# Two query tiles of a stick-breaking attention handled as one group, from scores to turned weights

## The diff under test

Query tiles 0 and 1 become one group with 384 columns per head (see `Z_COL`). A pair has three groups, (3), (2) and (0, 1), instead of four units. As three is odd, the pair of banks that a group uses now depends on the pair of heads too. The elementwise operations take a group at once, with 768 elements per partition for the last; scans and copies to `wt_b` stay one per tile. The orders on all engines are rewritten: the group's scores stand directly behind the turns of tile 2; its sums stand before the scaling of k on VectorE and its difference behind it; its exponential opens the next step on ScalarE; its turns come in the next step. In the drain the group's VectorE work stands before the reading of output block 4.

```diff
@@ -485,10 +485,13 @@
         qn, kn, vtok = [scr[:, 0], scr[:, 1]], [scr[:, 2], scr[:, 3]], [scr[:, 4], scr[:, 5]]
         sq_b, rstd_b, vT_b = scr[:, 6], scr[:, 7], scr[:, 8]
         wt_b = scr2[:, 0:8].rearrange("p (h i) t -> p h i t", h=2)
-        e_b = [scr2[:, 8 + 2 * j:10 + 2 * j] for j in range(ST)]
+        GROUPS = [(3,), (2,), (0, 1)]
+        NG = len(GROUPS)
+        Z_COL = [0, P, 0, 0]
+        Z_WIDTH = [sum(P * (j + 1) for j in js) for js in GROUPS]
+        SCANS = [2 * sum(len(js) for js in GROUPS[:n + 1]) for n in range(NG)]
+        e_b = [scr2[:, 8 + 2 * n:10 + 2 * n] for n in range(NG)]
         z_bank = [ps_zt[:, 0:2], ps_zt[:, 2:4]]
-        Z_SIDE = [0, 1, 1, 0]
-        Z_ORDER = [3, 2, 0, 1]
         att_unit = Unit("att", M_HEADS, DH, sq_b, rstd_b)
         att_turn = Turn("att_v", ps_o)
         first_sq, first_stat = [sq_b, scr[:, 9]], [ps_s[:], ps_o[:]]
@@ -502,38 +505,44 @@
         ohi_ready, olo_ready = ev("ohi_ready"), ev("olo_ready")
 
 
-        def unit(a, j, add=0):
-            return a.of(ST, Z_ORDER.index(j) + add)
-
-        def att_z(pe, a, j):
-            w = P * (j + 1)
-            if Z_ORDER.index(j) == 0:
+        def unit(a, n, add=0):
+            return a.of(NG, n + add)
+
+        def z_side(a, n):
+
+            return z_bank[(a.rep + n) % 2]
+
+        def att_z(pe, a, n):
+
+            if n == 0:
                 pe.wait_ge(qk_ready, a.of(2, 2))
-            if Z_ORDER.index(j) == 1 and a.rep == 0:
+            if n == 1 and a.rep == 0:
                 pe.wait_ge(au_ready, 3)
-            if Z_ORDER.index(j) >= 2 or a.rep:
-                pe.wait_ge(wt_second, unit(a, j, -1))
-                pe.wait_ge(wt_first, unit(a, j, -1))
+            if n >= 2 or a.rep:
+                pe.wait_ge(wt_second, unit(a, n, -1))
+                pe.wait_ge(wt_first, unit(a, n, -1))
             pe.sem_inc(pe_passed, 1)
+            for j in GROUPS[n]:
+                w = P * (j + 1)
+                for h in range(2):
+                    rows = slice(DH * h, DH * h + DH)
+                    for c in range(0, P, DH):
+                        ins = nc.tensor.matmul(z_side(a, n)[c:c + DH, h, Z_COL[j]:Z_COL[j] + w],
+                                               qn[a.rep % 2][rows, P * j + c:P * j + c + DH],
+                                               kn[a.rep % 2][rows, 0:w], start=True, stop=True, skip_group_check=True)
+            ins.then_inc(z_ready, 1)
+
+        def att_wt(pe, a, n):
+            pe.wait_ge(wexp_ready, unit(a, n, 1))
             for h in range(2):
-                rows = slice(DH * h, DH * h + DH)
-                for c in range(0, P, DH):
-                    ins = nc.tensor.matmul(z_bank[Z_SIDE[j]][c:c + DH, h, 0:w],
-                                           qn[a.rep % 2][rows, P * j + c:P * j + c + DH],
-                                           kn[a.rep % 2][rows, 0:w], start=True, stop=True, skip_group_check=True)
-            ins.then_inc(z_ready, 1)
-
-        def att_wt(pe, a, j):
-            pe.wait_ge(wexp_ready, unit(a, j, 1))
-            for h in range(2):
-                for i in range(j + 1):
-                    ins = nc.tensor.transpose(z_bank[Z_SIDE[j]][:, h, P * i:P * i + P], e_b[j][:, h, P * i:P * i + P],
+                for i in range(Z_WIDTH[n] // P):
+                    ins = nc.tensor.transpose(z_side(a, n)[:, h, P * i:P * i + P], e_b[n][:, h, P * i:P * i + P],
                                               mats[:, M_ID])
             ins.then_inc(wt_turned, 1)
 
         def att_pv(pe, b):
-            pe.wait_ge(wt_second, b.of(ST, ST))
-            pe.wait_ge(wt_first, b.of(ST, ST))
+            pe.wait_ge(wt_second, b.of(NG, NG))
+            pe.wait_ge(wt_first, b.of(NG, NG))
             pe.wait_ge(att_turn.done, b.of(1, 1))
             for i in range(ST):
                 for h in range(2):
@@ -667,24 +676,22 @@
             def ready(e, k, term):
                 e.wait_ge(olo_ready, k + 1)
 
-            att_z(pe, a, 3)
+            att_z(pe, a, 0)
             cut_pe(pe, T, 2, 0, ready, (au_ready, 3 * PAIRS - 1))
-            att_wt(pe, b, 1)
+            att_wt(pe, b, 2)
             cut_pe(pe, T, 3, 0, ready, (au_ready, 3 * PAIRS))
-            att_z(pe, a, 2)
+            att_z(pe, a, 1)
             att_pv(pe, b)
             cut_pe(pe, T, 3, 1, ready)
-            att_wt(pe, a, 3)
+            att_wt(pe, a, 0)
             cut_pe(pe, T, 4, 0, ready)
-            att_z(pe, a, 0)
-            att_wt(pe, a, 2)
+            att_z(pe, a, 2)
+            att_wt(pe, a, 1)
             att_turn.pe(pe, a, vT_b, (au_ready, a.of(3, 3)), (olo_ready, a.v))
             cut_pe(pe, T, 4, 1, ready)
-            att_z(pe, a, 1)
             cut_pe(pe, T, 5, 0, ready)
-            att_wt(pe, a, 0)
             whole_pe(pe, T, 0, [0, 1, 2], ready)
-            att_wt(pe, a, 1)
+            att_wt(pe, a, 2)
             whole_pe(pe, T, 0, [3, 4, 5], ready)
             att_pv(pe, a)
             whole_pe(pe, T, 1, [0, 1, 2, 3, 4, 5], ready)
...
         def att_drain_dve(dve, a, b):
             T = T_ATT_O
             att_u_dve(dve, a, 2, vT_b)
-            att_second_dve(dve, b, 1)
-            att_unit_dve(dve, a, 3)
+            att_second_dve(dve, b, 2)
+            att_unit_dve(dve, a, 0)
             cut_dve(dve, T, 2)
-            att_unit_dve(dve, a, 2)
-            att_second_dve(dve, a, 3)
+            att_unit_dve(dve, a, 1)
+            att_second_dve(dve, a, 0)
             att_olo_dve(dve, b)
             cut_dve(dve, T, 3)
-            att_second_dve(dve, a, 2)
+            att_second_dve(dve, a, 1)
             dve.wait_ge(pv_ready, a.of(1, -1))
             att_turn.dve(dve, a, vtok[a.rep % 2])
-            att_unit_dve(dve, a, 0)
+            att_unit_dve(dve, a, 2)
             cut_dve(dve, T, 4)
-            att_unit_dve(dve, a, 1)
-            att_second_dve(dve, a, 0)
             cut_dve(dve, T, 5)
-            att_second_dve(dve, a, 1)
+            att_second_dve(dve, a, 2)
             att_olo_dve(dve, a)
 
...
-            if a and a.rep: att_z(pe, a, 3)
+            if a and a.rep: att_z(pe, a, 0)
             k1 = KT // 2 if a.rep else 3
-            if g: gemm(pe, t, t.rep, h_rhs, ALL[:k1], True, False, None, free(0))
-            if a and not a.rep: att_z(pe, a, 3)
-            if b: att_wt(pe, b, 1)
-            if g: gemm(pe, t, t.rep, h_rhs, ALL[k1:], False, True)
+            gemm(pe, t, t.rep, h_rhs, ALL[:k1], True, False, None, free(0))
+            if a and not a.rep: att_z(pe, a, 0)
+            if b: att_wt(pe, b, 2)
+            gemm(pe, t, t.rep, h_rhs, ALL[k1:], False, True)
+            if a: att_z(pe, a, 1)
+            if b: att_pv(pe, b)
+            gemm(pe, t + 1, t.rep + 1, h_rhs, H1, True, False, None, free(1))
+            if a: att_wt(pe, a, 0)
+            att_unit.pe_stat(pe, g.map(2))
+            gemm(pe, t + 1, t.rep + 1, h_rhs, H2, False, True)
+            if a: att_wt(pe, a, 1)
             if a: att_z(pe, a, 2)
-            if b: att_pv(pe, b)
-            if g: gemm(pe, t + 1, t.rep + 1, h_rhs, H1, True, False, None, free(1))
-            if a: att_wt(pe, a, 3)
-            if g: att_unit.pe_stat(pe, g.map(2))
-            if g: gemm(pe, t + 1, t.rep + 1, h_rhs, H2, False, True)
-            if a: att_wt(pe, a, 2)
-            if a: att_z(pe, a, 0)
             if a: att_turn.pe(pe, a, vT_b, (au_ready, a.of(3, 3)), (olo_ready, a.v) if a.rep else None)
-            if g: gemm(pe, t + 2, t.rep, h_rhs, H1, True, False, None, free(2))
-            if g: att_unit.pe_stat(pe, g.map(2, 1))
-            if a: att_z(pe, a, 1)
-            if a: att_wt(pe, a, 0)
-            if g: gemm(pe, t + 2, t.rep, h_rhs, H2, False, True)
-
-
...
+            if b: att_wexp_act(act, b, 2)
             if a:
-                att_abs_act(act, a, 3)
-                att_exp_act(act, a, 3)
-            if b: att_wexp_act(act, b, 1)
-            if a: att_ln_act(act, a, 3)
+                att_abs_act(act, a, 0)
+                att_exp_act(act, a, 0)
+                att_ln_act(act, a, 0)
             if a and a.rep: split_hi(act, t + 1)
-            if b: att_first_act(act, b, 1)
+            if b: att_first_act(act, b, 2)
+            if a:
+                att_abs_act(act, a, 1)
+                att_exp_act(act, a, 1)
+                att_ln_act(act, a, 1)
+            if a: att_wexp_act(act, a, 0)
+            if b: att_ohi_act(act, b)
+            act.wait_ge(au_ready, t.of(1, 1))
+            att_unit.act_square(act, g.map(2), qn[g.rep % 2])
+            split_hi(act, t + 2)
+            if a: att_first_act(act, a, 0)
+            if a: att_wexp_act(act, a, 1)
+            att_unit.act_rstd(act, g.map(2), qk_ready, g.of(2))
+            act.wait_ge(au_ready, t.of(1, 2))
+            att_unit.act_square(act, g.map(2, 1), kn[g.rep % 2])
+            if a: att_first_act(act, a, 1)
             if a:
                 att_abs_act(act, a, 2)
                 att_exp_act(act, a, 2)
```

(174 more changed lines are left out.)

## What the kernel has to compute

```python
def stick_breaking_attention(q, k, v):
    """q, k, v: (B, H, S, dh). A[t,s] = beta[t,s] * prod_{s<j<t} (1 - beta[t,j]), s < t."""
    seq = q.shape[2]
    scale = 1.0 / math.sqrt(q.shape[-1])
    outs = []
    for t0 in range(0, seq, Q_BLOCK):
        t1 = t0 + Q_BLOCK
        z = jnp.einsum('bhqd,bhkd->bhqk', q[:, :, t0:t1], k[:, :, :t1]).astype(jnp.float32) * scale
        causal = jnp.arange(t1)[None, :] < (t0 + jnp.arange(Q_BLOCK))[:, None]
        log_stay = jnp.where(causal, jax.nn.log_sigmoid(-z), 0.0)
        log_between = lax.cumsum(log_stay, axis=3, reverse=True) - log_stay
        weights = jnp.where(causal, jnp.exp(jax.nn.log_sigmoid(z) + log_between), 0.0)
        outs.append(jnp.einsum('bhqk,bhkd->bhqd', weights.astype(v.dtype), v[:, :, :t1]))
    return jnp.concatenate(outs, axis=2)

def stick_breaking_mixer(h, w_qkv, q_gain, k_gain, w_o):
    ...
    qkv = h @ w_qkv
    q, k, v = jnp.split(qkv, 3, axis=-1)
    q = rmsnorm(q.reshape(bsz, seq, SB_HEADS, SB_HEAD_DIM), q_gain)
    k = rmsnorm(k.reshape(bsz, seq, SB_HEADS, SB_HEAD_DIM), k_gain)
    ...
    return o @ w_o
```

## The kernel as it stood

| what | value |
|---|---|
| time, median of 3 | 1777.39 us |
| the profiled execution's own time | 1777.86 us |
| its span in the profile | 1776.1 us |
| TensorE (PE) busy | 1756.8 us (99%) |
| VectorE (DVE) busy | 1033.7 us (58%) |
| ScalarE (ACT) busy | 887.7 us (50%) |
| GpSimd (POOL) busy | 900.3 us (51%) |
| granted TensorE clock | 1.00 in each 50 us from 0 to 400 |

### One profiled run, no edit

One profiled execution on the slowest core, in us unless ns is written; L12 is line 12 of the kernel. 1 busy time (PEld: TensorE's weight loads), 2 busy tenths in 40 slices (PEclk: granted clock), 3 DMA queues, 4 the chain that ended last, 5 costly groups with the idle time before them and its releaser, 6 DMA issues.

```text
span 1776.1 us, 28765 instructions
## 1 busy us (share of the span) xinstructions
PE 1756.8 (99%) x9800; PEld 1363.4 (77%) x9800; DVE 1033.7 (58%) x1654; ACT 887.7 (50%) x1374; POOL 900.3 (51%) x1087
## 2 busy tenths in 40 slices
PE   8999999999999999999999999999999999999999
PEld 5666678888888888888778888888776777777777
DVE  6777667621564369898776314643646565746462
ACT  6777754422343356767454223433466565556561
POOL 5333336665676534444266656666544436444443
PEclk9999999999999999999999999999999999999999
DMA  5111214433443222222245334532222222222212
GB/s 189 60 60 47 71 60 164 168 111 101 144 171 112 94 95 72 73 71 72 72 142 172 125 96 140 169 127 95 83 73 69 71 64 84 84 72 72 72 60 95
DMA packets 49636, 176.41 MB, mean 99 GB/s; under 512 B 5632, under 2 KB 5760, under 8 KB 49536
## 3 DMA queue, kind: packets, MB, share of 16 engines
q1 hardware_dynamic: 42192, 148.36, 25.3%
q10 hardware_dynamic: 7344, 26.74, 4.3%
HBM read 172.98 MB, written 2.10 MB: 99 GB/s over the span
## 4 chain that ended last, share of the span: by engine, by line
PE 88%; DVE 6%; ACT 4%; issue 2%; POOL 1%; DMA 0%; SPq 0%; ACTq 0%; DVEq 0%; POOLq 0%
PE ps_g L250 19%; PE ps_g L257 18%; PE ps_g L254 18%; PE ps_zt L254 7%; PE ps_zt L250 7%; PE ps_zt L257 7%; PE ps_s L1997 1%; PE ps_zt L530 1%; PE ps_s L423 1%; PE ps_o L540 1%; PE ps_zt L2052 1%; PE ps_o L2070 1%; PE ps_zt L1351 1%; PE ps_zt L521 1%; DVE h_lo L310 1%
## 5 line engine op out<-in xcount | busy, mean ns | idle before, releaser
L230 POOL TENSOR_TENSOR w_lo<-raw,w_hi 128x256 fp32r<-128x256 f32 x936 | 774.4, 858 | 717.8 <-ACT w_hi L222 716.7
L222 ACT ACTIVATE w_hi<-raw 128x1024 fp32r<-128x1024 f32 x272 | 286.7, 1054 | 332.3 <-PE ps_zt L257 243.5
L250 PE MATMUL ps_g<-h_hi,w_hi 128*128 128x512 f32 x1208 | 328.4, 407 | 0.6 <-DVE scr L2235 0.6
L257 PE MATMUL ps_g<-h_hi,w_lo 128*128 128x512 f32 x1208 | 308.3, 390 | 1.7 <-POOL w_lo L230 1.7
L254 PE MATMUL ps_g<-h_lo,w_hi 128*128 128x512 f32 x1208 | 308.2, 390 | 0.0
L250 PEld LDWEIGHTS ps_g<-h_hi,w_hi 128*128 128x128 f32 x1208 | 219.8, 188 | 67.8 <-issue 25.9
L257 PEld LDWEIGHTS ps_g<-h_hi,w_lo 128*128 128x128 f32 x1208 | 226.4, 188 | 51.2 <-POOL w_lo L230 3.3
L254 PEld LDWEIGHTS ps_g<-h_lo,w_hi 128*128 128x128 f32 x1208 | 226.8, 188 | 49.1 <-issue 0.2
L367 DVE TENSOR_TENSOR scr<-ps_zt,scr 128x512 f32<-128x512 f32 x32 | 22.1, 692 | 251.5 <-PE ps_zt L257 251.5
L1195 ACT ACTIVATE scr<-ps_g 128x512 f32<-128x512 f32 x64 | 38.3, 599 | 188.1 <-PE ps_g L257 188.1
L254 PE MATMUL ps_zt<-a_lo,w_hi 128*128 128x512 f32 x512 | 126.4, 389 | 0.0
(11 more groups left out here) (250 smaller groups left out, 2381.4 us busy)
## 6 DMA issues: line engine op xcount, KB each, us to landing
raw<-weights SPq DMA_DIRECT2D x271, 512.0 KB, 3.5
scr<-ada_weights ACTq DMA_DIRECT2D x48, 512.0 KB, 4.5
x<-x_tiles SPq DMA_DIRECT2D x8, 256.0 KB, 5.7
y<-x SPq DMA_DIRECT2D x8, 256.0 KB, 3.1
scr<-csil_dram ACTq DMA_DIRECT2D x2, 512.0 KB, 5.0
lvmask<-level_masks SPq DMA_DIRECT2D x1, 960.0 KB, 9.2
raw<-weights ACTq DMA_DIRECT2D x1, 512.0 KB, 4.5
mats<-squares SPq DMA_DIRECT2D x1, 448.0 KB, 7.5
```

The costliest lines, as they stand in the source:

```text
L222: nc.scalar.activation(w_hi[:, t.rep % 2], raw[:, raw_slot(t)], ACT.Copy).then_inc(whi_ready, 1)
L230: ins = nc.gpsimd.tensor_tensor(w_lo[:, t.rep % 2, ks], raw[:, raw_slot(t), ks], w_hi[:, t.rep % 2, ks].bitcast(F32), ALU.subtract)
L250: nc.tensor.matmul(bank[:], w_hi[:, t.rep % 2, kk], rhs(k)[0], start=(first and n == 0), stop=False)
L257: ins = nc.tensor.matmul(bank[:], w_lo[:, t.rep % 2, kk], rhs(k)[0], start=False, stop=(last and n == len(kts) - 1))
```

## A guess before measuring

It took TensorE, almost never idle in the first attention, as the bound, so only its waits count. 1777.4 - 2.2 (steps) + 1.1 (drain) = 1776.3 us, range 1774.2 to 1778.6.

## On the chip

Change in run time: +0.51%.

The kernel with the group takes 1787.76 us (median of 5 runs, 1786.19 to 1789.41) against 1777.47 us before: ratio 1.0051, interval 1.0040 to 1.0062. It is slower by 10.3 us between the medians, 9 us by the ratio, all of it before 270 us.

A forecast was written before the change was run, and what follows sets the result against it.

The forecast's parts named there:

- 2.2 us gained in the pipeline steps: First attention: six pairs of heads at 0.36 us each, from a vanished TensorE wait and one less switch.
- 1.1 us lost in the drain: Drain: TensorE wants block 4's bank at about 245.6, but the grouped chain ends near 246.0, before VectorE's 0.68 us read.
- 0.28 us of waiting in front of the turns: Previous pair's tile 1: turns wait for their exponential, once per pair, six times; the change removes this wait.
- 0.08 us for one switch less: Each pair on TensorE: one less switch between gemm and scores gives perhaps 0.08 us more.
- The failed step: k's scaling, behind all four scans on VectorE, ends near 112.2, before TensorE wants the next scores at 112.4.
- The named way to a slower time: Scans slowed beside GpSimd's subtractions: each pair waits 0.8 us, with the drain 1782 us; slower had chance 0.09.

The follow-up runs named there:

- the later split: Kernel after the change with only ScalarE's order changed: split of the next q weights behind the rstd of k; 1776.16 us, ratio 0.9991 to the kernel before.

## Review

### Why the prediction was wrong

The prediction said 1776.3 us, between 1774.2 and 1778.6, with 2.2 us gained in the pipeline steps and 1.1 us lost in the drain. Measured were 1787.76 us against 1777.47 us before, ratio 1.0051.

**The main cause.** The group puts all four scans of tiles 0 and 1 in a row in front of VectorE's scaling of k, and they fall exactly on GpSimd's subtraction for the weight split. Beside it the four scans take 3.41 us instead of 1.91, and the scaling 1.14 instead of 0.75 us. TensorE's next scores need that scaling and wait: 1.42 to 1.53 us of idle time in front of them, seven times, and a step takes 27.94 us instead of 27.03 us. With nothing changed but ScalarE's order, so that GpSimd starts about 3 us later, the scans took 1.91 us, the scaling ended 0.52 us before the scores started, the step took 26.39 us and the kernel 1776.16 us. The stretch of 1.89 us less that slack of 0.52 us is the wait of 1.4 us. With GpSimd left where it was and the scaling put between tile 0's and tile 1's scans (and the previous group's exponential one place later on ScalarE), the scans stayed stretched, but the step took 26.71 us and the kernel 1779.76 us. So the wait needs both, the stretch and the place behind all four scans. Of the loss of 10.3 us in the traces the steps, with the stretch that leads up to them, have 6.4 us, and the drain has 3.9 us.

**The gain in the steps was right, and too small.** The prediction read 0.28 us of waiting in front of the turns of the previous pair's last tile, and 0.08 us for one switch less. The wait did vanish: these turns start 0.92 us after the gemm piece before them instead of 1.20 us. With the other waits out of the way a step is 26.39 us, which is 0.64 us less than before, not 0.36 us. The term that was too small is the joining of the blocks, put at 0.08 us. From start to start, the scores of tiles 0 and 1 take 0.81 us as one block against 0.38 and 0.59 us as two, their turns 0.58 us against 0.42 and 0.19 us, and the way from the statistics matmul into the gemm piece 1.79 us against 1.97 us: 0.37 us together.

**The failed step: durations taken from rows with GpSimd idle.** The prediction had k's scaling end 0.2 us before TensorE wants it, and so put this wait at nothing in its sum. It used mean durations of the kernel before (it names scans of 0.72 and 0.45 us, so 2.34 us for four). In the steps of that kernel tile 1's scans had GpSimd idle beside them, and tile 0's ended within 0.3 us of GpSimd's start. The new place has GpSimd beside all four: they took 3.41 us and the scaling 1.14 instead of 0.75 us, together some 1.45 us more than assumed. In place of the slack of 0.2 us stood a wait of 1.4 us in each step. The kernel before already showed the effect. Between 90 and 252.4 us its scans of 512 columns took 1583 ns on average, but that is no scan's own time: two of them took 2.34 us together with GpSimd idle, two 3.39 us with it running:

```profile
40.35 2.34 DVE L952 TENSOR_TENSOR_SCAN scr<-mats,scr 128x512 f32<-128x512 f32 x2
...
92.24 3.95 POOL L230 TENSOR_TENSOR w_lo<-raw,w_hi 128x256 fp32r<-128x256 f32 x3 [8.64 <-ACT w_hi L222]
92.28 3.39 DVE L952 TENSOR_TENSOR_SCAN scr<-mats,scr 128x512 f32<-128x512 f32 x2
```

The chain had to be laid over GpSimd's timeline, not only over ScalarE's and TensorE's.

**The named way to a slower time was the one that happened, and it was priced too low.** It said that scans slowed by GpSimd's subtractions would make each pair wait 0.8 us and give 1782 us. The wait was near 1.5 us, seven times, and the net loss in the steps 6.4 us (0.98 + 5.40 us). A slower time was given 9% in all, though the sum left a slack of only 0.2 us. Nor do its terms make 1782: from 1777.4 us, with the drain's 1.1 us and six waits of 0.8 us, they make 1783.3, or 1781.1 where the gain is kept.

**The drain: the right place, half the size.** The prediction had TensorE wait 1.1 us for the bank of output block 4, since VectorE reads it only behind the group's sums. TensorE waited 2.26 us there. These scans too ran beside GpSimd and took 3.40 us, where the prediction had 2.34; that is nearly all of the 1.16 us between the two waits. After it the granted clock fell to 0.50 for some 3.3 us in the profiled execution (three matmuls in 1.48 us instead of 0.85), which the prediction had not counted. The drain took 35.79 instead of 31.90 us. With the read of block 4 put ahead of the group's maximum and scans it took 32.93 us and the kernel 1784.90 us. With the later split alone, the idle time of 2.27 us remained but the clock did not fall in its profiled execution; that drain took about 34.2 us (216.01 to 250.23), so the half clock cost about 1.6 us.

**The sum closes.** With both edits, the later split and the earlier read, the kernel took 1774.14 us, ratio 0.9979 to before. At a mean clock of 1.000 its span is 1772.2 us against 1775.6 us before, 3.4 us less: 0.5 us in the stretch up to the second pair's first scores and 3.9 us in six steps are gained, and the drain is 1.0 us longer. That 1.0 us is the part of the loss that stays: TensorE waits 1.05 us there for the group's last exponential, since the grouped chain is longer than those of the single tiles. Nothing else is left for the copies per tile or the alternating banks to cost on TensorE's path.

**The contention, instance by instance.** The scans and the scaling, with both inputs in SBUF, took 0.25 to 0.44 us longer on average beside GpSimd. Such a mean mixes instances too: one by one from 110.38 on, the scans of the kernel after took 0.42, 0.90, 1.16 and 1.16 us and the scaling 1.14 us, against 0.42, 0.40, 0.67, 0.67 and 0.75 us in the kernel with the later split. So the first scan lost nothing, the other three 0.5 us each and the scaling 0.4 us. The difference (L951, one input in PSUM) ran beside GpSimd in the drain, at 251.99, for all but 0.14 of its 0.96 us, and took 0.94 us at 114.77 with GpSimd idle. The Trainium skill, page "SBUF — State Buffer", section "Who interferes with whom", says that a VectorE instruction with two SBUF inputs contends with a GpSimd instruction that reads SBUF, and one with at most one SBUF input, outside the 2-port modes, does not. The trace agrees with both. What sets the 0.5 us was not tried.

What stays open: why the clock falls in some executions and not in others after the same wait. Over executions the kernel after has three levels of span, 1784.4, 1786.0 and 1787.6 us, at mean clocks of 1.000, 0.999 and 0.998, and the kernel before two, 1775.6 and 1777.2 us, at 1.000 and 0.999. The traces at 1.000 (the kernel before, and the kernel with the later split) show no fall, and those at 0.999 one each: in the drain for the kernel after, near 45 us for the other three, behind a wait of 1.91 us that both kernels have. So each step of 1.6 us is taken for one fall; no execution at 0.998 was traced. Part of the difference between medians (10.3 us, against 8.8 us between the levels at a clock of 1.000) is then how often the clock fell.

### What to carry to other kernels

When operations are grouped, lay the new chain over the timeline of every engine that can slow it, GpSimd above all, and take each duration from an instance with the same neighbour running; a mean over a group of rows mixes both kinds. What stands behind a group on an in-order engine inherits the whole group's length: put the operation that the bottleneck engine waits for in front of it, or between its parts. A slack smaller than what one stretched instruction adds (0.5 us here) is no slack.

### What the runs showed of the hardware

- GpSimd's fp32 subtraction and VectorE's scans and scalings with two SBUF inputs slow each other. On average a 128x256 scan took 1158 ns, against 667 ns in the kernel with the later split, a 128x128 scan 662 against 412 ns (the first of four 0.42 us, the second 0.90 us), a 128x512 scaling 1143 against 752 ns, and GpSimd's four 128x256 subtractions 3.93 against 2.83 us. VectorE's difference with one input in PSUM did not move (0.96 us beside GpSimd, 0.94 us without).
- Behind a single TensorE wait of 2.26 us, in a stretch that is otherwise full, the granted clock fell from 1.00 to 0.50 for some 3.3 us, which cost about 1.6 us; in another kernel's execution, with a wait of 2.27 us at the same place, it did not. The Trainium skill, page "TensorE: Matmul & The Clock Gate", section "What's actually happening", has the two levels, 1.2 and 2.4 GHz, and the trace agrees with 0.50 and 1.00.
